# Expert rows split into keys and values, the values gathered 8 tokens x 16 experts at a time and summed by 32-column products

## The chip, the core and the metric

One core of a Trainium2 chip runs the whole program. The metric is the device time of one execution in microseconds (us). The kernel before took 1836.81 us, the median of three runs between 1828.66 and 1837.27.

## The reference

The program computes two blocks on 256 tokens of width 1024, all in float32. The first block has differential attention beside a Mamba2 scan, a norm, and a feed-forward layer of retrieved experts. The second has two layers, a gated recurrence and a sparse attention, each with a dense MLP behind it. The change lies in the retrieved experts:

```python
def peer_ffn(h, w_query, sub_keys, expert_u, expert_v):
    ...
    def one_block(tb):
        q = (tb @ w_query).reshape(-1, PEER_HEADS, 2, PEER_HALF_DIM)
        sc = jnp.einsum('thjd,jkd->thjk', q, sub_keys).astype(jnp.float32)
        val, idx = lax.top_k(sc, PEER_TOPK)
        ...
        top_s, pos = lax.top_k(cand_s, PEER_TOPK)
        eidx = jnp.take_along_axis(cand_i, pos, axis=-1)
        g = jax.nn.softmax(top_s, axis=-1)
        act = jax.nn.gelu(jnp.einsum('thkd,td->thk', expert_u[eidx], tb), approximate=False)
        wts = (g * act.astype(jnp.float32)).astype(tb.dtype)
        return jnp.einsum('thk,thkd->td', wts, expert_v[eidx])
    ...
```

For every token and each of 8 heads, 16 of 16,384 experts are picked. An expert is a key row u and a value row v of 1024 numbers each. The token h is multiplied with the 16 keys, each dot product goes through a Gelu and is weighted with a softmax gate, and the values are summed with these weights over all 8 x 16 = 128 pairs of a head and a rank. `expert_u` and `expert_v` lie side by side in one array `peer_uv`, so that one row of 8 KB holds u and v of an expert.

## The kernel before

**Stages.** The front (to about 498 us) is the first block up to the queries. Then comes the gather stage, in which the experts are fetched and summed while the second block already runs on the first half of the tokens. Behind a short joint the rest of the second block follows, almost all of it products on TensorE (PE). Tokens lie on the 128 partitions in two token tiles.

**Slots.** The gather stage is a loop over 256 slots n, written out by hand in parallel on each engine (L1118 on PE, L1317 on GpSimd, that is POOL, L1707 on ScalarE, that is ACT, L2497 on VectorE, that is DVE). A slot is one token tile (n // 128), one head and one rank: j = n // 16 counts the heads of both tiles, 0 to 15. A slot has these steps:

- POOL issues one gather (L1330), an indirect DMA by which each of the 128 partitions receives the expert row of its token, 8 KB, 1 MB in all. The row numbers are a column of EIDX. It goes to one of eight buffers `UV`, which lie in the arrays AUX (four), CONV (three) and V (one); from slot 200 on seven are left. POOL first waits until the buffer's former slot is used up.
- DVE multiplies the u half with the tokens H2T and sums along the row: `dot(n)` (L2277), one number per partition.
- ACT does `gelu(n)` (L1560) and `weight(n)` (L1567) on one column, and writes a diagonal matrix of the 128 weights, DIAG (L1575).
- PE adds the v half, weighted: `weigh_value(n)` (L951 to L960) multiplies eight 128x128 chunks of v with the diagonal and accumulates in PSUM, transposed, model dimension on the partitions, tokens on the columns. A product in float32 is two PE instructions, so a slot has 16. Its last product frees the buffer.
- For 46 odd slots (143 to 149, 169 to 251) DVE does this sum instead: `add_value` (L2280 to L2289) adds weight times v into ACC, and `add_vector_sum` (L1112) brings ACC into PSUM once, at slot 254.

`add_ffn` (L2291) adds the sum, gated, to the residual stream X at the end of each token tile.

**Beside the slots.** DVE picks the experts of a head two heads ahead (`pick_keys`, `pick_pairs`, `pick_experts`, L2207 to L2261: a top 16 of each key half, a top 16 of the pairs, their row numbers) and finishes the gates. From slot 128 on PE works on the second block for token tile 0, placed by slot number: rec_in at 143 to 150, rec_out at 168 to 171, up0 at 178 to 193, down0 at 194 to 209, att_in at 216 to 222, the attention at 223 to 251, and att_out at 253, 254, 255 and behind the loop. Each such step is `tile2` (L962 on), 32 PE instructions with one weight tile of 1 MB. After the loop come the mean and variance of token tile 1 and then up1, the first large group of products, which opens the block of PE work that ends the kernel.

**Queues.** SyncE (SP) streams the weight tiles in a fixed order into four ring slots, and into three more that take the place of gather buffers late in the stage; a tile is loaded when the tile that held its slot is used up. Each of the 16 DMA engines carries the packets of SP's loads and of POOL's gathers. Later SP also loads the 16 heads' attention bias for 128 tokens, 2,048 rows of 1 KB (2 MB in all). PSUM banks 4 to 7 are handed out in a fixed cycle by a list of jobs, JOBS; an engine that opens a bank waits until the bank's last job was read.

## Time and profile before

| | |
|---|---|
| median of three runs | 1836.81 us (1828.66 to 1837.27) |
| span of the profiled execution | 1839.3 us |
| PE busy | 1668.4 us, 91% of the span |
| DVE busy | 925.1 us, 50% |
| ACT busy | 568.1 us, 31% |
| POOL busy | 338.7 us, 18% |
| moved by DMA | 563.18 MB, 306 GB/s on the mean |

The profile is of one execution, 2.5 us longer than the median. A busy share is a mean over the span, and the stages differ: which resource is out must be read by stretches. Line numbers are those of the kernel before; "out<-in" names the arrays that an instruction writes and reads, and a releaser is the instruction or transfer that ended a wait.

### The profile page before, as it was taken

How to read it: one execution, taken by the hardware profiler on the slowest of the kernel's cores; microseconds unless marked ns; L12 is line 12 of the kernel's file. 1: busy time of each engine (PE TensorE's matmuls, PEld its weight loads, DVE VectorE, ACT ScalarE, POOL GpSimd, SP SyncE). 2: the span in 40 equal slices, each digit the busy share in tenths (PEclk: the TensorE clock that was granted, in tenths of full speed). 3: DMA queues.
4: the chain of work that ended last, by engine and by line, in shares of the span. 5: the costliest groups of instructions: out<-in, count | busy, mean ns of one | idle time of the engine just before them, and what ended most of it. 6: DMA issues, size and time to landing. Idle time of an engine off the chain costs nothing.

```text
span 1839.3 us, 30829 instructions
## 1 busy us (share of the span) xinstructions
PE 1668.4 (91%) x12436; PEld 1576.8 (86%) x12436; DVE 925.1 (50%) x2354; ACT 568.1 (31%) x1534; POOL 338.7 (18%) x319
## 2 busy tenths in 40 slices
PE   4999999999979888878897899777699999999998
PEld 4887878888979888877897899777689999989998
DVE  5643565551475566666977764469643210231200
ACT  0112225830244443534564321235513110131100
POOL 0100000000133444445332312126300000020000
PEclk9999999999989999989999999888899999999999
DMA  9863357354198999999999999999867988755883
GB/s 398 355 252 110 121 121 253 130 224 144 73 390 344 420 420 420 417 418 421 416 420 408 421 420 409 421 384 380 341 253 251 334 293 293 260 188 205 284 298 137
DMA packets 85453, 563.18 MB, mean 306 GB/s; under 512 B 8848, under 2 KB 17584, under 8 KB 17984
## 3 DMA queue, kind: packets, MB, share of 16 engines
q0 software_dynamic: 39776, 289.46, 38.6%
q1 hardware_dynamic: 37856, 247.66, 36.4%
q10 hardware_dynamic: 7680, 24.11, 4.1%
q8 instruction: 98, 1.61, 0.4%
q14 instruction: 43, 0.35, 0.1%
HBM read 556.96 MB, written 4.23 MB: 305 GB/s over the span
## 4 chain that ended last, share of the span: by engine, by line
PE 69%; DMA 14%; DVE 7%; ACT 5%; issue 4%; POOL 1%; another core or an unknown queue 0%; SPq 0%; ACTq 0%; DVEq 0%; POOLq 0%
PE PS L979 30%; PE PS L672 18%; PE PS L958 8%; DMA AUX<-in_peer_uv_dram,SCR 4%; DMA V<-in_peer_uv_dram,SCR 4%; DMA CONV<-in_peer_uv_dram,SCR 4%; DMA ring<-in_stream_dram 3%; DVE PROJ L2277 2%; PE PS L743 2%; PE PS L718 1%; PE PS L874 1%; PE PS L907 1%; ACT PROJ L1575 1%; ACT L1560 1%; DVE SCR L2214 1%
## 5 line engine op out<-in xcount | busy, mean ns | idle before, releaser
L958 PE MATMUL PS<-PROJ,AUX 128*128 128x128 f32 x1712 | 225.2, 291 | 69.2 <-ACT PROJ L1575 69.2
L958 PEld LDWEIGHTS PS<-PROJ,AUX 128*128 128x128 f32 x1712 | 213.5, 204 | 77.4 <-ACT PROJ L1575 77.0
L979 PE MATMUL PS<-H,ring 128*128 128x128 f32 x2272 | 263.4, 277 | 4.1 <-DMA ring<-in_stream_dram 2.2
L979 PEld LDWEIGHTS PS<-H,ring 128*128 128x128 f32 x2272 | 259.7, 194 | 5.2 <-issue 4.3
L672 PE MATMUL PS<-H,ring 128*128 128x256 f32 x1056 | 235.6, 383 | 0.0
L1330 POOL DMA_INDIRECT AUX<-in_peer_uv_dram,SCR x124 | 139.1, 1121 | 477.8 <-PE PS L958 247.0
L672 PEld LDWEIGHTS PS<-H,ring 128*128 128x128 f32 x1056 | 201.6, 192 | 29.4 <-issue 2.1
L958 PE MATMUL PS<-PROJ,CONV 128*128 128x128 f32 x1248 | 164.9, 292 | 37.6 <-ACT PROJ L1575 37.4
L979 PE MATMUL PS<-PROJ,ring 128*128 128x128 f32 x1664 | 192.8, 276 | 3.2 <-DMA ring<-in_stream_dram 3.2
L979 PEld LDWEIGHTS PS<-PROJ,ring 128*128 128x128 f32 x1664 | 189.6, 193 | 5.0 <-DMA ring<-in_stream_dram 3.9
L958 PEld LDWEIGHTS PS<-PROJ,CONV 128*128 128x128 f32 x1248 | 157.6, 207 | 41.6 <-ACT PROJ L1575 41.3
L2277 DVE CUSTOM_DVE_ANT_0 PROJ<-AUX,PROJ 128x1024 f32<-128x1024 f32 x124 | 150.2, 1223 | 57.9 <-DMA AUX<-in_peer_uv_dram,SCR 54.1
L2277 DVE CUSTOM_DVE_ANT_0 PROJ<-CONV,PROJ 128x1024 f32<-128x1024 f32 x99 | 120.4, 1222 | 71.6 <-DMA CONV<-in_peer_uv_dram,SCR 71.4
L1330 POOL DMA_INDIRECT CONV<-in_peer_uv_dram,SCR x99 | 118.1, 1193 | 177.6 <-PE PS L958 105.0
L1560 ACT ACTIVATE small<-small 128x1 f32<-128x1 f32 x256 | 50.9, 199 | 284.2 <-DVE small L2277 279.4
L2396 DVE TENSOR_TENSOR X<-PS,X 128x256 f32<-128x256 f32 x32 | 13.5, 423 | 182.4 <-PE PS L979 182.4
L979 PE MATMUL PS<-PROJ,AUX 128*128 128x128 f32 x896 | 103.1, 275 | 0.0
L979 PEld LDWEIGHTS PS<-PROJ,AUX 128*128 128x128 f32 x896 | 101.5, 192 | 0.7 <-issue 0.5
L1575 ACT ACTIVATE PROJ<-con,small 128x128 f32<-128x128 f32 x210 | 84.4, 402 | 19.5 <-ACT small L1567 0.4
L1339 POOL TENSOR_TENSOR PROJ<-PROJ 128x256 f32<-128x256 f32 x12 | 8.7, 725 | 418.5 <-ACT PROJ L1604 418.5
L979 PE MATMUL PS<-H,AUX 128*128 128x128 f32 x736 | 84.1, 275 | 0.0
L672 PE MATMUL PS<-PROJ,ring 128*128 128x256 f32 x384 | 83.3, 379 | 0.0
(373 smaller groups left out, 2107.5 us busy)
## 6 DMA issues: line engine op xcount, KB each, us to landing
ring<-in_stream_dram SPq DMA_DIRECT2D x177, 1024.0 KB
AUX<-in_stream_dram SPq DMA_DIRECT2D x51, 1024.0 KB, 4.9
AUX<-in_ada_dram POOLq DMA_DIRECT2D x16, 1024.0 KB, 9.7
PROJ<-in_ada_dram ACTq DMA_DIRECT2D x4, 1024.0 KB, 20.0
AUX<-in_ada_dram SPq DMA_DIRECT2D x4, 1024.0 KB, 20.3
AUX<-in_stream_dram ACTq DMA_DIRECT2D x4, 1024.0 KB, 9.6
PROJ<-in_stream_dram ACTq DMA_DIRECT2D x3, 1024.0 KB, 38.4
bias_skewed<-AUX ACTq DMA_DIRECT2D x1, 3072.0 KB, 42.2
```

Of the source, the lines that this page charges most:

```text
L672: mm = pe.matmul(acc(n, c), w[:, k, c * P:(c + 1) * P], src[:, g * DC + k, :], start=(g == 0 and k == 0 and (c == 0 or groups == 1)), stop ...
L718: mm = pe.matmul(PS[:, t, c * TOK:(c + 1) * TOK], w[:, k, c * P:(c + 1) * P], H[:, k, :], start=(k == 0 and c == 0), stop=(k == DC - 1), s ...
L743: mm = pe.matmul(acc(n, c), H[:, k, c * P:(c + 1) * P], w[:, k, :], start=(k == 0), stop=(k == DC - 1))
L874: mm = pe.matmul(o[:, c * P:(c + 1) * P], w[:, k, c * P:(c + 1) * P], MIX[:, k, us(u)], start=(k == 0), stop=(k == DC - 1))
L907: mm = pe.matmul(o[:, c * P:(c + 1) * P], w[:, k, c * P:(c + 1) * P], H[:, k, us(u)], start=(k == 0), stop=(k == DC - 1))
L958: mm = pe.matmul(y_chunk(t, c), UV[b][:, D + c * P:D + (c + 1) * P], DIAG[turn % ND], start=(k == 0 and c % 4 == 0), stop=(k == SPT - 1), ...
L979: mm = pe.matmul(acc2(u, n)[:, c * P:(c + 1) * P], w[:, k, c * P:(c + 1) * P], src, start=(g == 0 and k == 0 and (c == 0 or groups == 1)), ...
L1330: pool.indirect_dma_start(out=UV[b], out_offset=None, in_=io["peer_uv"], in_offset=bass.IndirectOffsetOnAxis(ap=EIDX[:, n // SPT, n % SPT: ...
L1560: act.activation(GEL[:, n % 16:n % 16 + 1], DOT[:, n % 16:n % 16 + 1], ACT.Gelu).then_inc(S("gelu_ready"), 1)
L1575: act.activation(DIAG[turn % ND], ident, ACT.Copy, scale=W16[:, col:col + 1]).then_inc(S("diag_ready"), 1)
L2214: did(dve.max_index(x[:, half:half + 8], v[:, half:half + 8], r))
L2277: dve.tensor_tensor_reduce(PRODS[n % 2], UV[b][:, 0:D], H2T[:, n // SPT, :], 1.0, 0.0, ALU.mult, ALU.add, DOT[:, n % 16:n % 16 + 1]).then_ ...
```

## The change

Keys and values are gathered apart. The 8 KB rows of `peer_uv` are read as two rows of 4 KB each, u at 2e and v at 2e + 1, and each of the eight buffers becomes two half buffers. GATHERS lists the 512 gathers: in slot n the keys of n, then the values of slot n - 16, one head earlier; in the first head of each token tile there are no values, and the last head's 16 values follow behind the tile's last keys. A key buffer is free after its dot (which now writes its products into that buffer), a value buffer after the product that reads it; 16 half buffers are in turn, 14 from slot 200 on.

A gather of values no longer has one expert for each of 128 tokens but all 16 experts of a head for 8 tokens. For that VIDX holds the row numbers in that order: DVE spreads a head's 128 x 16 numbers against a pattern (KEYS_SPREAD), PE multiplies them with a constant (`spread_keys`), and DVE copies the result out (`value_keys`). The weights take the same way once per head: one Gelu of 16 columns on ACT, gates spread and `weights` on DVE, `spread_weights` on PE, and `place_weights` on DVE, which sets the weights of 8 tokens into the right 8 of 32 columns. Then `add_values` sums four gathers at a time: each is the moving operand of two products with 512 columns, its weights the 32 stationary columns, and the four gathers go to the four column quarters of the array, each to its own 32 rows of PSUM. So the sum has tokens on the partitions. At the end of a token tile ACT copies it out (`y_out`, two instructions), PE turns it by eight transposes (`value_columns`), and `add_ffn` reads the result.

The one-column Gelu and weight steps, the diagonals, DVE's 46 value sums and `add_vector_sum` go. At the end the last att_out tile, the last four value groups and the sum of squares for mlp1 alternate on PE, and DVE does all four residuals of att_out and the norm of mlp1 before `add_ffn(1)`. Some small constants are set up in the front, and a few loads share semaphores. The core of the diff:

```diff
+def plan_gathers():
+    out = []
+    for n in range(TT * SPT):
+        out.append(("u", n))
+        if n // TOPK % HEADS:
+            out.append(("v", n - TOPK))
+        if n % SPT == SPT - 1:
+            out += [("v", n - TOPK + 1 + i) for i in range(TOPK)]
+    return out
...
-BY_VECTOR = [n for n in range(TT * HEADS * TOPK) if n % 2 and (143 <= n < 151 or 168 <= n < 252)]
...
+        HALF_BUFFERS = [home[:, D * i:D * (i + 1)] for home in UV for i in range(2)]
+        ROWS_OF_UV = io["peer_uv"].rearrange("e (j d) -> (e j) d", j=2)
...
+        def gather_done(e, gather):
+            kind, n = gather
+            e.wait_ge(S("dot_ready" if kind == "u" else "value_added"), n + 1)
...
+            def spread_weights(j):
+                o = open_bank(pe, ("vw", j))
+                pe.wait_ge(S("weights_spread"), j + 1)
+                made(pe.matmul(o[:, 0:TOPK], flat(SPREAD[j % 2]), OF_EIGHT, start=True, stop=True), ("vw", j))
+            def add_values(m):
+                j, q = m // TOPK, m % TOPK // 4
+                u = j // HEADS
+                if q == 0:
+                    wait_taken(pe, ("vw", j))
...
+                for i in range(2):
+                    for s in range(4):
+                        if i == 0:
+                            landed(pe, ("v", m + s))
+                        mm = pe.matmul(y_half(u, i)[32 * s:32 * s + 32, :], PLACED[j % 2][:, s, q, :],
+                                       buffer(("v", m + s))[:, 512 * i:512 * (i + 1)],
+                                       start=(j % HEADS == 0 and q == 0), stop=(j % HEADS == HEADS - 1 and q == 3), skip_group_check=True)
+                        if i == 1:
+                            mm.then_inc(S("value_added"), 1)
+            def value_columns(u):
+                for q in range(2):
+                    o = open_bank(pe, ("yt", u, q))
+                    pe.wait_ge(S("y_copied"), 2 * u + q + 1)
+                    for c in range(4):
+                        mm = pe.transpose(o[:, c * P:(c + 1) * P], H2T[:, u, (4 * q + c) * P:(4 * q + c + 1) * P], ident)
+                    made(mm, ("yt", u, q))
...
-                if n in TENSOR_TURN:
-                    weigh_value(n)
+                if k == 1 and j % HEADS:
+                    spread_weights(j - 1)
...
+                if k % 4 == 3 and j % HEADS:
+                    add_values(TOPK * (j - 1) + k - 3)
+                if n % SPT == SPT - 1:
+                    spread_weights(j)
+                    if n == SPT - 1:
+                        for q in range(4):
+                            add_values(TOPK * j + 4 * q)
+                if n == SPT:
+                    value_columns(0)
...
+            add_values(SLOTS_ALL - TOPK)
             tile2(0, "att_out", 3)
+            add_values(SLOTS_ALL - TOPK + 4)
+            square_sum(0, "mlp1")
+            add_values(SLOTS_ALL - TOPK + 8)
+            add_values(SLOTS_ALL - TOPK + 12)
+            value_columns(1)
             o = open_bank(pe, ("mean", 1))
...
+            for gather in GATHERS:
+                kind, n = gather
+                b = BUFFER_OF[gather]
...
+                if n % TOPK == 0 and kind == "v":
+                    wait_taken(pool, ("vi", n // TOPK))
...
-                if LAP[n]:
-                    pool.wait_ge(S(f"uv_used{b}"), LAP[n])
+                if LAP[gather]:
+                    gather_done(pool, BEFORE[gather])
+                if kind == "u":
+                    at = EIDX[:, n // SPT, n % SPT:n % SPT + 1]
+                else:
+                    j, q, s = n // TOPK, n % TOPK // 4, n % 4
+                    at = VIDX[:, TOPK * j + 4 * s + q:TOPK * j + 4 * s + q + 1]
                 pool.indirect_dma_start(
-                    out=UV[b], out_offset=None, in_=io["peer_uv"],
-                    in_offset=bass.IndirectOffsetOnAxis(ap=EIDX[:, n // SPT, n % SPT:n % SPT + 1], axis=0),
+                    out=HALF_BUFFERS[b], out_offset=None, in_=ROWS_OF_UV,
+                    in_offset=bass.IndirectOffsetOnAxis(ap=at, axis=0),
                 ).then_inc(S(f"uv_landed{b}"), 16)
...
+            def gelu(j):
+                act.wait_ge(S("dot_ready"), TOPK * (j + 1))
+                act.activation(GEL[j % 2], DOT[j % 2], ACT.Gelu).then_inc(S("gelu_ready"), 1)
+            def y_out(u):
+                act.wait_ge(S("value_added"), SPT * (u + 1))
+                for i in range(2):
+                    act.activation(H2T[:, u, 512 * i:512 * (i + 1)], y_half(u, i), ACT.Copy).then_inc(S("y_copied"), 1)
...
+            def value_keys(j):
+                wait_made(dve, ("vi", j))
+                taken(dve.tensor_scalar(VIDX[:, TOPK * j:TOPK * (j + 1)], bank(("vi", j))[:, 0:TOPK], 2.0, 1.0, ALU.mult, ALU.add), ("vi", j))
...
+                landed(dve, ("u", n))
...
+                dve.tensor_tensor_reduce(u, u, H2T[:, n // SPT, :], 1.0, 0.0, ALU.mult, ALU.add, DOT[j % 2][:, k:k + 1])\
+                    .then_inc(S("dot_ready"), 1)
+            def weights(j):
+                dve.wait_ge(S("gelu_ready"), j + 1)
+                settle()
+                dve.tensor_tensor(SPREAD[j % 2], GATES_SPREAD[j % 2], over(GEL[j % 2], 8), ALU.mult).then_inc(S("weights_spread"), 1)
+            def place_weights(j):
+                wait_made(dve, ("vw", j))
+                if j >= 2:
+                    dve.wait_ge(S("value_added"), TOPK * (j - 1))
...
-                if n - 2 in VECTOR_TURN:
-                    add_value(n - 2)
                 if k == 0:
+                    if j % HEADS:
+                        weights(j - 1)
                     gates(j)
+                if k == 2 and j % HEADS:
+                    place_weights(j - 1)
...
+            for t in range(4):
+                residual2(0, "att_out", t)
+            rms2(0, "mlp1", "mlp_g", 8)
             add_ffn(1)
```

## Rows read from the trace of the kernel before

**Rows 1.** The page's forty slices: DMA share in tenths, and GB/s.

```profile
DMA  9863357354198999999999999999867988755883
GB/s 398 355 252 110 121 121 253 130 224 144 73 390 344 420 420 420 417 418 421 416 420 408 421 420 409 421 384 380 341 253 251 334 293 293 260 188 205 284 298 137
```

**Rows 2.** Stretches: us, busy PE/PEld/DVE/ACT/POOL, granted clock, DMA share, GB/s.

```profile
498.00:604.00 106.00, 94.84 (x764) 92.57 (x763) 69.78 (x188) 44.69 (x131) 41.97 (x38) 0.95 0.93 364
604.00:863.00 259.00, 220.94 (x1704) 211.41 (x1704) 169.38 (x415) 110.56 (x337) 111.50 (x97) 0.96 1.01 419
863.00:1200.00 337.00, 295.78 (x2517) 290.91 (x2516) 224.21 (x516) 130.56 (x335) 94.69 (x86) 0.97 1.01 417
1200.00:1332.00 132.00, 97.70 (x740) 93.11 (x739) 99.20 (x215) 62.34 (x178) 53.05 (x40) 0.86 0.94 371
1357.00:1839.00 482.00, 471.66 (x4131) 465.64 (x4131) 103.44 (x286) 75.79 (x189) 19.36 (x23) 0.99 0.73 259
```

**Rows 3.** Timeline, DVE and PE: start us, duration us, instruction [idle before <-releaser].

```profile
860.18 1.23 DVE L2277 CUSTOM_DVE_ANT_0 PROJ<-CONV,PROJ 128x1024 f32<-128x1024 f32 x1 [1.29 <-DMA CONV<-in_peer_uv_dram,SCR]
...
1331.53 3.74 PE L979 MATMUL PS<-PROJ,ring 128*128 128x128 f32 x32
1332.18 1.22 DVE L2277 CUSTOM_DVE_ANT_0 PROJ<-V,PROJ 128x1024 f32<-128x1024 f32 x1 [1.22 <-DMA V<-in_peer_uv_dram,SCR]
...
1342.25 1.95 PE L958 MATMUL PS<-PROJ,V 128*128 128x128 f32 x16
...
1357.23 13.80 PE L979 MATMUL PS<-H,ring 128*128 128x128 f32 x96 [1.08 <-DVE H L2334]
```

**Rows 4.** Timeline, PE: eight products of 64 columns, then eight of 128.

```profile
1312.15 0.66 PE L1108 MATMUL PS<-PROJ,AUX 128*64 128x128 f32 x8
1312.73 1.16 PE L1100 MATMUL PS<-PROJ 128*128 128x128 f32 x8
```

**Rows 5.** Groups by line, shape: count | busy us, mean ns | idle before.

```profile
L1330 POOL DMA_INDIRECT AUX<-in_peer_uv_dram,SCR x124 | 139.1, 1121 | 477.8 <-PE PS L958 247.0 <-DVE SCR L2261 177.8 <-DVE PROJ L2286 45.4
...
L1330 POOL DMA_INDIRECT CONV<-in_peer_uv_dram,SCR x99 | 118.1, 1193 | 177.6 <-PE PS L958 105.0 <-DVE PROJ L2286 55.0 <-issue 12.7
...
L2286 DVE SCALAR_TENSOR_TENSOR PROJ<-CONV,small,PROJ 128x1024 f32<-128x1024 f32 x20 | 26.7, 1336 | 6.7 <-ACT small L1567 6.7
...
L793 PE MATMUL PS<-CONV,con 128*128 128x512 f32 x16 | 7.4, 599 | 0.0
...
L1694 ACT ACTIVATE PROJ<-PS 128x512 f32<-128x512 f32 x12 | 7.0, 586 | 5.5 <-PE PS L1088 5.5
```

**Rows 6.** Table by stretches, columns as in rows 2: a load of small rows.

```profile
1438.00:1450.00 12.00, 12.00 (x110) 12.00 (x109) 1.28 (x3) 1.28 (x4) 1.91 (x3) 1.00 1.06 391
```

**Rows 7.** DMA issues of that load: count, KB each, median us to landing.

```profile
CONV<-bias_skewed SPq DMA_DIRECT2D x1, 2048.0 KB, 11.9
```

**Rows 8.** Timeline, POOL and DVE, columns of rows 3: gathers, a dot.

```profile
497.70 1.03 POOL L1330 DMA_INDIRECT AUX<-in_peer_uv_dram,SCR  x1 [177.81 <-DVE SCR L2261]
...
519.37 1.23 DVE L2277 CUSTOM_DVE_ANT_0 PROJ<-AUX,PROJ 128x1024 f32<-128x1024 f32 x1
519.47 1.94 POOL L1330 DMA_INDIRECT CONV<-in_peer_uv_dram,SCR  x1 [0.37 <-PE PS L958]
...
557.50 0.94 POOL L1330 DMA_INDIRECT AUX<-in_peer_uv_dram,SCR  x1 [0.30 <-issue]
...
1322.24 1.47 POOL L1330 DMA_INDIRECT V<-in_peer_uv_dram,SCR  x1 [1.00 <-PE PS L958]
```

**Rows 9.** Line L1330: what idle time before it waited for (us, times).

```profile
  PE PS L958: 374.1, 166
...
  DVE PROJ L2286: 122.2, 28
```

**Rows 10.** View of line L2277: duration ns min/median/max, first and last start us.

```profile
L2277 DVE CUSTOM_DVE_ANT_0 PROJ<-AUX,PROJ x124: 1209/1224/1264, 508.4 to 1319.1; 128x1024 f32<-128x1024 f32 x124
```

**Rows 11.** Timeline, SP's queue, columns as in rows 3.

```profile
1342.44 9.74 SPq L635 DMA_DIRECT2D ring<-in_stream_dram  x4
```

More of the change, by code:

```diff
@@ L631, in _ @@
                 elif previous(e) is None:
[L632 removed]
+                    home_done(sp, slot - SLOTS)
                 else:
@@ L1707, in _ @@
             for n in range(SLOTS_ALL):
-                gelu(n)
-                weight(n)
+                if n % TOPK == 0 and n % SPT:
+                    gelu(n // TOPK - 1)
+                if n == SPT:
+                    gelu(HEADS - 1)
+                    y_out(0)
                 if n - 1 in HALF_AT:
@@ L1799, in _ @@
             act.activation(CTOK[:, 0, :], CTOKS[0][:, 0, :], ACT.Copy).then_inc(S("first_kept"), 1)
-            for t in range(4):
-                squares_of(0, "mlp1", "att_out", t)
             squares(1, "ln2")
-            root(0, "mlp1")
             root(1, "var", EPS_COL)
```

252 lines of the change are left out of this document (139 added, 113 removed).

## The prediction

> **What bounds the kernel now.** The page's forty slices come first [rows 1]: the DMA line and the GB/s line show a plateau of about 420 GB/s at a full DMA share from slice 13 on. The table by stretches gives its edges [rows 2]. From the first gather at 498 us to the last dot at 1332 us the DMA engines are the resource that is out: 419 and 417 GB/s at a share of 1.01 in the two middle stretches, 364 GB/s in the first and 371 in the last. TensorE (PE) is busy there too, 221 of 259 us and 296 of 337, but not full. After 1357 us the DMA share falls to 0.73 and PE is busy 471.7 of 482 us: there PE is the bound. So the kernel is a front, a gather stage of 834 us at the pace of the DMA engines, a joint of 25 us, and 482 us of PE work. The change touches the stage and the joint. The front gets only a few small constant operations; the 482 us behind the joint keep work and order, and I let them move as a block. What must be worked out is when that block starts: 1357.23 us now [rows 3].
>
> **What the change takes off and cannot gain by.** Products of values fall from 16 PE instructions of 128 columns per slot to 16 of 512 columns per four slots. A 512-column instruction of that type costs 0.46 us (7.4 us for 16) [rows 5], so a group of four costs 7.4 us if its four column quarters run one after another and 1.9 us if they run side by side, against 4 x 1.95 today [rows 3]. Two halves of the array do run side by side: eight instructions of 64 columns took 0.66 us, eight full ones 1.16 us [rows 4]. No row shows four quarters. ScalarE (ACT) loses 210 diagonals and nearly all its one-column work. VectorE (DVE) loses 45 accumulating adds of about 1.3 us [rows 5], some 59 us, and gains five small operations per head, each bounded by a dot's 1.22 us [rows 10] and mostly far below it: 0 to 98 us, I take 30 since four of the five write 128 columns or fewer. None of this sets the pace where the DMA engines are full: I count it at nothing there. Its cover is the DMA queue; where the queue runs dry, in the last stretch, it can count, see C.
>
> **A. Rows of 4 KB instead of 8 KB.** The bytes stay, the packets double: 256 slots of 128 packets become 512 gathers of 128. What a packet costs beyond its bytes can be read where small rows are loaded: in 1438 to 1450 us, 391 GB/s were moved at a full share [rows 6] while 2 MB came in 2,048 rows of 1 KB [rows 7]. Against 420 GB/s that is 0.83 us lost over 128 packets per engine, 6.5 ns each. A slot has 8 more packets per engine and one more completion: 59 ns, times 256 slots 15 us, about 8 in each half of the stage. Ends: 0 if the split rows are free, 30 if a 4 KB packet loses twice as much as one of 1 KB.
>
> By the Trainium skill, "DMA: Bandwidth & Descriptors", section Specifications, transfers from 512 B up run at line rate, which would make A nothing; the stretch above shows a loss at 1 KB, so the measurement decides.
>
> **B. GpSimd (POOL) issues 512 gathers instead of 256.** With nothing to wait for, a gather takes 0.94 us and the next begins 0.30 us after it [rows 8]: a pitch of 1.24 us, 2.48 us for the two gathers of a slot, just under the 2.50 us that 1.05 MB take at 420 GB/s. But one can last 1.94 us [rows 8], with means of 1.12 and 1.19 us by group [rows 5]. The cause can be seen: the one at 519.47 us starts 0.10 us into a dot and takes 1.94 us; the one at 557.50 follows with DVE free and takes 0.94 [rows 8]. A dot in progress holds a gather up until it ends. There is one dot per slot as before, so I take today's mean, 1.16 us: a pitch of 1.46 to 1.47 us, 2.93 us per slot, more than the 2.56 us that the DMA needs. In the first half (slots 0 to 127, hardly any other loads) POOL then sets the pace: 497.7 + 256 x 1.47 = 874 us for the last issue, landing some 4 us later (an estimate), against the dot of slot 127 at 860.2 us now [rows 3]: **+18 us**, A's first 8 included. Low end: no dot ever in the way, so the DMA paces, 8 us for packets less the 14 us that the slow start loses now ((420-364)/420 x 106): -6. High end: in every slot one gather is held for a full microsecond, 3.48 us per slot, 445 us: +87.
>
> The Trainium skill, "SBUF — State Buffer", section SBUF: two separate sides, says that whichever of the two operations starts first keeps the shared ports, so that gathers would hold up dots as well, and 512 of them more than 256. The dots say otherwise: 124 of 1209 to 1264 ns [rows 10], none stretched by half a microsecond. I count nothing for it.
>
> **C. The second half.** 863 to 1332 us moved 189 MB by the table [rows 2], 134 of them gathers and 55 weight tiles and the like; a slot takes 3.7 us, and POOL's 2.93 us fit. DMA: +8 us from A. Against it, in 1200 to 1332 us the engines moved 371 GB/s, 15 us short of 420, and POOL's gathers wait 374 us in all for PE's value products and 122 us for DVE's adds [rows 9]; a u buffer will be free right after its dot. Between 0 and 15 us come back; I take half, **-7**. New waits: DVE stands at a head's first slot for a Gelu and at its third for a PE product; the dots behind them queue, and POOL waits for the dots. I put this at nothing; its cover is a look-ahead of 16 half buffers, eight slots. If that is gone it costs 1 to 2 us per head.
>
> **D. The joint.** Now 25 us lie between the last dot's landing (1332.18) and the first up1 product (1357.23), because att_out and the last value sums come after it [rows 3]. Afterwards the 16 value gathers of the last head (about 20 us) follow the last u gather, and att_out, its residuals and the norm of the first token tile run under them. Behind the last landing remain one value group (1.9), two ACT copies of 0.59 [rows 5], eight transposes (1.2, as eight full products [rows 4]) and the sums, mean and variance of the second tile, which today fill at most the 13 us from the last value product's end (1344.2) to 1357.2 and share them with att_out; I take 11 of those. That is some 15 us: **-10**, ends -8 and -12. But the four ring tiles that SP loads from 1342 us now [rows 11] are released by att_out and so move in among those last gathers: four times 2.5 us, 0 to 10, I take **+7**. PE idles before the block and starts it at a lower granted clock (0.86 in 1200 to 1332 us, 0.99 behind [rows 2]): 0 to 5, I take **+3**.
>
> **Sum.** 18 + 8 - 7 - 10 + 7 + 3 = +19 us. The profiled execution spans 1839.3 us and the median of the runs is 1836.8, 2.5 less; 1839.3 + 19 - 2.5 gives **1856 us**.
>
> **Rivals.** (1) *POOL takes the DMA engines' place for good.* If gathers and dots fall into step so that each slot pays a full microsecond, B is +87 and the sum +88: 1925 us. For it: both follow one rhythm then. Against it: today's mean delay is 0.22 us. (2) *The quarters do not overlap* and PE becomes the bound in the slots with a weight tile: 3.7 [rows 3] + 1.9 = 5.6 us against 5.1 for the DMA, some 45 slots (up0, down0, att_in and others), +20 us on top: 1876 us. Against it: the halves overlap. (3) *Faster: buffers that are freed apart keep the DMA queue full.* Place: the first and last stretch. B at its low end (-6), in the second half +8 and all of the 15 us back, -10 in the joint with the ring tiles and the clock at nothing: -23 us, 1814 us. It decides from the point where POOL's pitch stays under 1.28 us, so that the DMA and not POOL paces. Against it: 1.16 + 0.30. (4) *No change:* the ends of B and C cancel the rest: 1837 us. (5) *The fixed cost of a gather shows*: if 256 more gathers cost their 1.24 us in the open, +317 us, 2154 us. Against it: the last gather was issued 10 us before its dot [rows 3, 8], so gathers overlap.
>
> The Trainium skill, "DMA: Bandwidth & Descriptors", section Anatomy of one DMA, gives each DMA a fixed cost of about 2 us; by it rival 5 would be +512 us. The trace does not bear it out as a price in the open, since a slot now takes 2.5 to 2.8 us with about ten us in flight.
>
> **How the numbers follow.** Forecast (+9 to +45 us) 0.52; rival 1 0.13; rival 2 0.05; rival 5 0.02; rival 4 0.16; rival 3 0.12. Slower by over 0.5% is the forecast with rivals 1, 2 and 5: 0.72; within 0.5% (9 us, about what a measurement of this kernel can tell from no change) 0.16; faster 0.12. The range takes in rival 4, half of rival 3 and the lower part of rival 1: 1822 to 1905 us; the likeliest case alone spans 1846 to 1882.
>
> **What would show it.** Right: in the first half gathers follow each other at 1.4 to 1.5 us with hardly a wait in front, and the stretch to slot 127 falls below 419 GB/s; the last value landing lies at 1350 to 1375 us; the up1 block starts 15 to 18 us behind it and lasts 482 us. A is right if a gather-only stretch at a full share moves some 410 GB/s. Wrong: POOL waiting for PE or DVE in the first half; value groups of 7 us; up1 starting before 1348 us; or a block behind the joint that is longer or shorter than 482 us, which nothing here foresees.

## The result

The changed kernel takes 1873.16 us, the median of four runs (1869.71 to 1878.64); the kernel before takes 1837.04 us beside it. The ratio is 1.0206 (95% interval 1.0178 to 1.0234): 36 us slower by the medians, 38 by the ratio. The profiled execution spans 1873.6 us against 1839.3 us, 34.3 us more; the lines below come from it.

The page's forty slices of the changed kernel, DMA share in tenths and GB/s, against [rows 1]:

```profile
DMA  9863366354379999999999999999977988855884
GB/s 399 361 235 105 136 127 256 133 205 138 143 299 407 409 386 398 395 400 392 321 389 411 415 414 364 413 403 332 391 280 248 336 294 295 282 183 203 287 296 137
```

The plateau of 420 GB/s is gone. From slice 12 on, counted from 0, the share stands at 9 as before, but the slices reach 386 to 415, with holes in slices 19 (321), 24 (364) and 27 (332); slice 11 has 299 at a share of 7. The page's line for the queue that carries the gathers (packets, MB, share of 16 engines' span), of the changed kernel and then of before:

```profile
q0 software_dynamic: 76640, 289.47, 39.6%
```

```profile
q0 software_dynamic: 39776, 289.46, 38.6%
```

The same bytes hold the 16 engines for 0.396 x 1873.6 = 742 us instead of 0.386 x 1839.3 = 710 us, 32 us more.

The table by stretches of the changed kernel, columns as in [rows 2]; the first three lines have the same bounds, the fourth ends at the last landing and the fifth begins at up1:

```profile
498.00:604.00 106.00, 67.41 (x376) 47.13 (x376) 79.98 (x219) 22.17 (x48) 72.62 (x64) 0.81 0.91 351
604.00:863.00 259.00, 158.19 (x529) 44.70 (x530) 165.96 (x409) 23.80 (x44) 202.14 (x184) 0.78 1.01 396
863.00:1200.00 337.00, 264.24 (x1872) 200.41 (x1870) 190.87 (x483) 47.24 (x88) 180.73 (x165) 0.86 0.99 390
1200.00:1381.00 181.00, 131.19 (x801) 76.20 (x801) 92.64 (x246) 33.20 (x80) 112.54 (x104) 0.85 0.98 380
1394.00:1873.00 479.00, 469.09 (x4133) 463.30 (x4132) 101.57 (x278) 76.26 (x190) 19.38 (x23) 0.99 0.73 253
```

In 498 to 863 us TensorE (PE) is busy 29% less and ScalarE (ACT) 70% less; where the DMA engines were full, neither had set the pace. GpSimd (POOL) is busy 202 of 259 us, and the DMA engines move 396 and 390 GB/s where they moved 419 and 417.

The timeline of the changed kernel at the marks of [rows 3]: VectorE (DVE) at the dots of slots 128 and 255, SP's load of the ring tiles, then PE in the joint:

```profile
878.29 1.22 DVE L2398 CUSTOM_DVE_ANT_0 AUX<-AUX,PROJ 128x1024 f32<-128x1024 f32 x1 [18.66 <-DMA AUX<-in_peer_uv_dram,SCR]
...
1349.22 1.23 DVE L2398 CUSTOM_DVE_ANT_0 V<-V,PROJ 128x1024 f32<-128x1024 f32 x1 [1.30 <-DMA V<-in_peer_uv_dram,SCR]
...
1350.16 14.99 SPq L690 DMA_DIRECT2D ring<-in_stream_dram  x4
...
1358.14 2.41 PE L1032 MATMUL PS<-AUX,PROJ 128*32 128x512 f32 x16
...
1382.03 1.43 PE L1032 MATMUL PS<-AUX,PROJ 128*32 128x512 f32 x3
...
1394.18 8.02 PE L1064 MATMUL PS<-H,ring 128*128 128x128 f32 x54
```

The dot of slot 128 comes 15.4 us later than before (878.3 against 862.8), though the first gather starts 3.3 us earlier (494.4 against 497.7); the last dot comes 17.0 us later, up1 37.0 us later, and the block behind it is 2.7 us shorter (479.4 against 482.1). So the first half lost 15, the second half up to its last dot another 1.6, and the way from the last dot to up1 grew from 25 to 45 us. That last step is longer because 16 gathers of values, 8.4 MB, still follow the last dot; by the DMA records the last of them lands at 1381 us. From there to up1 it is 13 us, against 25 before.

### The profile page after: what moved, and what is told of

Its sections match the earlier page's. It is cut to its first block, busy times and chain, and to the rows that moved or that the text cites. A ratio compares the mean times of both kernels' runs of the same rounds, so it can differ in the third digit from the quotient of the medians.

```text
span 1873.6 us, 25203 instructions
## 1 busy us (share of the span) xinstructions
PE 1561.4 (83%) x10164; PEld 1238.4 (66%) x10164; DVE 890.1 (48%) x2384; ACT 342.2 (18%) x807; POOL 606.1 (32%) x575
## 4 chain that ended last, share of the span: by engine, by line
PE 58%; DMA 17%; POOL 12%; DVE 7%; issue 5%; ACT 1%; SPq 0%; DVEq 0%; POOLq 0%
PE PS L1064 27%; PE PS L727 17%; DMA V<-in_peer_uv_dram,SCR 7%; DMA CONV<-in_peer_uv_dram,SCR 7%; POOL CONV L1437 6%; POOL AUX L1437 5%; PE PS L1032 3%; DMA AUX<-in_peer_uv_dram,SCR 2%; PE PS L929 2%; PE PS L798 1%; POOL V L1437 1%; PE PS L773 1%; DVE AUX L2398 1%; DMA ring<-in_stream_dram 1%; DVE CONV L2398 1%
## 5 line engine op out<-in xcount | busy, mean ns | idle before, releaser
L1437 POOL DMA_INDIRECT AUX<-in_peer_uv_dram,SCR x248 | 273.4, 1102 | 376.8 <-DVE SCR L2374 177.8
L1032 PE MATMUL PS<-AUX,PROJ 128*32 128x512 f32 x496 | 197.2, 740 | 80.6 <-DVE PROJ L2413 42.2
L1032 PE MATMUL PS<-CONV,PROJ 128*32 128x512 f32 x396 | 188.4, 812 | 76.2 <-DMA CONV<-in_peer_uv_dram,SCR 74.7
L1437 POOL DMA_INDIRECT CONV<-in_peer_uv_dram,SCR x198 | 218.0, 1101 | 73.6 <-issue 64.9
L1064 PEld LDWEIGHTS PS<-PROJ,ring 128*128 128x128 f32 x1664 | 190.4, 194 | 13.3 <-issue 12.1
L2398 DVE CUSTOM_DVE_ANT_0 AUX<-AUX,PROJ 128x1024 f32<-128x1024 f32 x124 | 149.8, 1221 | 94.5 <-DMA AUX<-in_peer_uv_dram,SCR 94.3
L2398 DVE CUSTOM_DVE_ANT_0 CONV<-CONV,PROJ 128x1024 f32<-128x1024 f32 x99 | 120.3, 1224 | 115.8 <-DMA CONV<-in_peer_uv_dram,SCR 115.7
L1064 PE MATMUL PS<-PROJ,AUX 128*128 128x128 f32 x896 | 103.1, 275 | 0.0
L1064 PEld LDWEIGHTS PS<-PROJ,AUX 128*128 128x128 f32 x896 | 101.5, 192 | 0.7 <-issue 0.5
L1032 PE MATMUL PS<-V,PROJ 128*32 128x512 f32 x132 | 83.4, 780 | 21.4 <-DMA V<-in_peer_uv_dram,SCR 21.3
L1064 PEld LDWEIGHTS PS<-H,AUX 128*128 128x128 f32 x736 | 83.1, 192 | 0.0
```

The costliest lines, as they stand in the source:

```text
L1032: mm = pe.matmul(y_half(u, i)[32 * s:32 * s + 32, :], PLACED[j % 2][:, s, q, :], buffer(("v", m + s))[:, 512 * i:512 * (i + 1)], start=(j ...
L1064: mm = pe.matmul(acc2(u, n)[:, c * P:(c + 1) * P], w[:, k, c * P:(c + 1) * P], src, start=(g == 0 and k == 0 and (c == 0 or groups == 1)), ...
L1437: pool.indirect_dma_start(out=HALF_BUFFERS[b], out_offset=None, in_=ROWS_OF_UV, in_offset=bass.IndirectOffsetOnAxis(ap=at, axis=0),).then_ ...
L2398: dve.tensor_tensor_reduce(u, u, H2T[:, n // SPT, :], 1.0, 0.0, ALU.mult, ALU.add, DOT[j % 2][:, k:k + 1])\
```

## The experiments

Every kernel ran beside the kernel before on the same chip, and each ratio is against that. The table puts the stretches side by side, read from the starts of the dots in each trace (us; "0 to 32" is from the dot of slot 0 to that of slot 32; "land" is the last landing of a gather). Each row is one profiled execution, a few us off its median: from the changed kernel to a_short_dots the row loses 41 us, the medians 35.

| kernel | 0 to 32 | 32 to 127 | 127 to 143 | 143 to 208 | 208 to 255 | to land | land to end | ratio (interval) |
|---|---|---|---|---|---|---|---|---|
| before | 95.0 | 256.8 | 42.8 | 262.8 | 166.4 | -0.4 | 507.6 | 1 |
| changed | 86.0 | 265.4 | 60.3 | 270.4 | 165.8 | 31.9 | 492.5 | 1.0206 (1.0178 to 1.0234) |
| b_split4k | 99.8 | 266.3 | 45.6 | 277.2 | 165.8 | -0.4 | 505.2 | 1.017 (1.0146 to 1.0193) |
| a_short_dots | 72.8 | 260.4 | 48.1 | 267.7 | 157.8 | 31.7 | 492.7 | 1.001 (0.9988 to 1.0033) |
| a_short_ends | 72.7 | 265.1 | 49.8 | 272.9 | 166.6 | 31.1 | 492.3 | 1.0119 (1.0097 to 1.0142) |
| a_psum1 | 85.4 | 259.7 | 57.9 | 268.1 | 166.5 | 31.5 | 492.7 | 1.0182 (1.0157 to 1.0207) |
| a_psum2_ring | 86.4 | 259.7 | 58.0 | 264.7 | 165.7 | 22.2 | 492.9 | 1.0121 (1.0101 to 1.0141) |
| a_ring_late | 85.4 | 264.6 | 59.6 | 268.6 | 166.5 | 22.7 | 491.5 | 1.015 (1.0127 to 1.0173) |

Within the old order of gathers, and within the new one, stretches compare one by one. Between the two orders only sums do: in 0 to 32 the new order has 16 gathers of values less to bring (8.4 MB, 20 us at 420 GB/s), and it brings them in 127 to 143 and, for the second tile, behind slot 255.

Three theories were on trial first. P: POOL's pitch is what costs, 512 issues that dots hold up. Q: the packets of 4 KB are what costs. R: it is the new order and the waits between the engines. S came later: DVE is the bound where only keys are gathered.

**Splitting the gathers alone.** b_split4k keeps the kernel before and splits each gather:

```diff
-                pool.indirect_dma_start(
-                    out=UV[b], out_offset=None, in_=io["peer_uv"],
-                    in_offset=bass.IndirectOffsetOnAxis(ap=EIDX[:, n // SPT, n % SPT:n % SPT + 1], axis=0),
-                ).then_inc(S(f"uv_landed{b}"), 16)
+                for half, rows in ((0, EIDX), (1, VIDX)):
+                    pool.indirect_dma_start(
+                        out=UV[b][:, D * half:D * half + D], out_offset=None, in_=ROWS_OF_UV,
+                        in_offset=bass.IndirectOffsetOnAxis(ap=rows[:, n // SPT, n % SPT:n % SPT + 1], axis=0),
+                    ).then_inc(S(f"uv_landed{b}"), 16)
...
```

> The kernel before, with every gather issued as two gathers of 128 rows of 4 KB, the key half and then the value half, into the two halves of the same buffer; the order of the slots, the dots, the diagonals and the sums stay as they were. Both theories expect it to be slower: P and Q put the dot of slot 128 some 12 to 18 us behind 862.8 us, and the end 15 to 40 us behind before, since packets and issues are both doubled. The later joint of the changed kernel is not in it: the last landing to the first up1 product should stay at 25 us. If the new order of gathers and the waits between engines (theory R) are what costs, it is within 9 us of before.

Measured: 1868.34 us, ratio 1.017, some 31 us slower. Its table by stretches in the first half:

```profile
604.00:863.00 259.00, 211.84 (x1619) 202.30 (x1617) 165.90 (x411) 107.20 (x325) 195.95 (x183) 0.95 1.02 400
```

400 GB/s and 196 us of POOL, nearly as in the changed kernel, with the old sums and the old order. So the split by itself can cost most of what the change costs. It doesn't show that the new order costs nothing: here the loss lies in 32 to 127 (9.6 us) and 143 to 208 (14.4 us), and the changed kernel, which loses in other places too, gains behind the last landing. Nor does the run tell whether it is the packets or the issues.

**Issues without small packets.** b_two64 keeps rows of 8 KB and gives each gather to two instructions of 64 partitions:

```diff
+                for half, k in ((0, n % SPT), (P // 2, (n ^ 1) % SPT)):
+                    pool.indirect_dma_start(
+                        out=UV[b][half:half + P // 2, :], out_offset=None, in_=io["peer_uv"],
+                        in_offset=bass.IndirectOffsetOnAxis(ap=EIDX[0:P // 2, n // SPT, k:k + 1], axis=0),
...
```

> The kernel before, with every gather issued as two gathers of 64 partitions, rows of 8 KB as before: GpSimd issues 512 gathers, the DMA engines still carry 128 packets of 8 KB per slot. The second gather takes the row numbers of the other slot of its pair for tokens 0 to 63, so the experts of tokens 64 to 127 are wrong rows of the same number and size; nothing is left out of the time. Theory P (GpSimd's pitch): the split of the gathers costs time because GpSimd issues twice as many, at 1.40 to 1.47 us each. If a gather of 64 rows holds GpSimd as long as one of 128 (0.94 us alone), the dot of slot 128 comes 12 to 18 us later than the 862.8 us of before, packets of more than 1.3 times their usual length rise from 0.3% to over 1% in 604 to 863 us, and the whole is 12 to 30 us slower. Theory Q (packets of 4 KB are what costs): the packets stay, so at most 3 us slower. If a gather of 64 rows turns out to take well under 0.9 us, both expect no change.

Measured: 2264.9 to 2327.4 us, over 400 us slower, which neither theory foresaw. Its table by stretches, and the view of its gather line (duration in ns: min, median, max):

```profile
604.00:863.00 259.00, 177.62 (x1158) 165.16 (x1158) 107.30 (x252) 72.86 (x221) 122.26 (x118) 0.87 1.02 275
```

```profile
L1331 POOL DMA_INDIRECT AUX<-in_peer_uv_dram,SCR x248: 883/889/1912, 497.9 to 1729.3; - x124
```

The DMA engines are full at 275 GB/s: over the gather stage a packet of 8 KB takes 487 ns in the median instead of 312. So the run says nothing for or against either theory; a gather to half of the partitions is slow by itself (last section). It does show that 64 rows hold POOL for 0.89 us, hardly less than the 0.94 us of 128.

**Dots out of the way.** a_short_dots is the changed kernel with short dots:

```diff
-                dve.tensor_tensor_reduce(u, u, H2T[:, n // SPT, :], 1.0, 0.0, ALU.mult, ALU.add, DOT[j % 2][:, k:k + 1])\
+                dve.tensor_tensor_reduce(u[:, 0:64], u[:, 0:64], H2T[:, n // SPT, 0:64], 1.0, 0.0, ALU.mult, ALU.add, DOT[j % 2][:, k:k + 1])\
```

> The changed kernel, with dots over 64 of the 1024 columns only: the rest of each key product is left out. All gathers, value sums and waits stay. Theory P: without a dot of 1.2 us in its way each gather takes 0.94 us, the pitch falls from 1.40 in 604 to 863 us to 1.24 us, the DMA queue stays filled, packets of more than 1.3 times their usual length fall from 1.8% to under 0.7%, and the time falls by 15 to 30 us against the changed kernel. Theory Q: the DMA engines are full with packets of 4 KB whatever GpSimd does, so the time stays within 5 us of the changed kernel. The last dot's own length is worth about 1 us.

Measured: 1838.01 us, ratio 1.001. The whole loss is gone, more than theory P asked for. The table by stretches and the gather queue's line:

```profile
498.00:604.00 106.00, 74.00 (x395) 47.26 (x395) 47.64 (x240) 22.28 (x48) 71.37 (x76) 0.86 1.01 402
604.00:863.00 259.00, 163.70 (x564) 47.74 (x562) 76.48 (x405) 24.89 (x46) 180.41 (x191) 0.81 1.03 410
863.00:1200.00 337.00, 275.11 (x1962) 211.15 (x1962) 121.29 (x530) 49.58 (x93) 156.54 (x162) 0.85 1.01 402
```

```profile
q0 software_dynamic: 76640, 289.47, 39.9%
```

Theory Q falls: the small packets are still there (0.399 x 1832.6 = 731 us of engine time, 21 more than before) and the kernel is as fast as before. But a short dot does two things: it no longer holds a gather, and it leaves DVE free. Most of the gain sits in three stretches of the table: 0 to 32 (13 us), 127 to 143 (12 us) and 208 to 255 (8 us). A hold that is the same in every slot would have spread it evenly. So the next two runs part hold from load.

**The hold alone.** In the trace of the changed kernel, gathers that start inside a dot wait for its end: of those that start with more than 0.3 us of the dot left, the median ends 0.81 us behind it. The few that start inside an operation with one operand in PSUM don't (four of 0.95 us at L2596). a_psum1 uses that: the first tile's tokens go to two PSUM banks, and the dots read them there.

```diff
+                if n == 11:
+                    for i in range(2):
+                        act.wait_ge(S(f"job_taken{i}"), BEFORE_WINDOW[i])
+                        wait_taken(act, ("h2", i))
+                    for i in range(2):
+                        act.activation(PS[:, 4 + i, :], H2T[:, 0, 512 * i:512 * (i + 1)], ACT.Copy).then_inc(S("first_kept"), 1)
...
+                tokens = H2T[:, n // SPT, :]
+                if 16 <= n < SPT:
+                    tokens = PS[:, 4:6, :].rearrange("p b n -> p (b n)")
...
-                dve.tensor_tensor_reduce(u, u, H2T[:, n // SPT, :], 1.0, 0.0, ALU.mult, ALU.add, DOT[j % 2][:, k:k + 1])\
+                dve.tensor_tensor_reduce(u, tokens, u, 1.0, 0.0, ALU.mult, ALU.add, DOT[j % 2][:, k:k + 1])\
```

> The changed kernel, with the tokens of the first token tile copied once into two PSUM banks and the dots of slots 16 to 127 reading them there instead of from SBUF; in return the small PE jobs of that half take turns in two banks instead of four. Nothing is left out. Theory P1 (a gather is held by a VectorE operation that reads two operands from SBUF, not by any long VectorE operation): the dots last about as long (1.1 to 1.4 us), but the gathers of the first half take 0.94 to 0.97 us instead of 1.10, GpSimd's pitch falls to 1.25 us, the dot of slot 128 comes 12 to 20 us earlier than 878.3 us, and the whole is 10 to 20 us faster than the changed kernel's 1873. Theory P2 (any dot of 1.2 us holds a gather, whatever it reads): gathers stay at 1.10 us, no gain. Theory S (the short dots gained because VectorE was free, not because of the gathers): no gain either, since VectorE is as busy as before.

Timeline of a_psum1, DVE and POOL:

```profile
702.44 1.22 DVE L2416 CUSTOM_DVE_ANT_0 CONV<-PS,CONV 128x1024 f32<-128x1024 f32 x1
703.01 0.93 POOL L1444 DMA_INDIRECT AUX<-in_peer_uv_dram,SCR  x1 [0.30 <-issue]
```

Its table by stretches:

```profile
604.00:863.00 259.00, 166.43 (x546) 46.10 (x544) 168.61 (x412) 23.79 (x44) 180.99 (x192) 0.79 1.03 410
```

Its groups of the dots, by where the tokens lie (PROJ in SBUF, PS in PSUM; mean ns behind the comma):

```profile
L2416 DVE CUSTOM_DVE_ANT_0 AUX<-PROJ,AUX 128x1024 f32<-128x1024 f32 x68 | 82.6, 1223 | 79.7 <-DMA AUX<-in_peer_uv_dram,SCR 79.6
...
L2416 DVE CUSTOM_DVE_ANT_0 AUX<-PS,AUX 128x1024 f32<-128x1024 f32 x56 | 67.3, 1220 | 18.1 <-DMA AUX<-in_peer_uv_dram,SCR 16.8 <-issue 1.2
```

The gather at 703.01 us starts in the middle of a dot and takes 0.93 us. In 604 to 863 us POOL spends 181 us on 192 gathers, 0.94 us each, where the changed kernel spent 202 on 184, 1.10 each; the DMA engines move 410 GB/s with the same packets. So P1 holds in its mechanism and P2 falls: this dot holds a gather while both of its operands lie in SBUF, and not with one in PSUM, though it lasts 1.22 us either way. The size fell short of P1, which asked for 10 to 20 us: slots 32 to 127 gain 5.8 us, and the whole is 7 us faster than the changed kernel by the medians and 4 by the ratios, whose intervals overlap. Slots 0 to 32 gain nothing.

a_psum2_ring does the same for slots 132 to 207 of the second tile and, with a_ring_late's edit (below), holds back the weight tiles:

> As the run before, and the second token tile's tokens are copied into the same two banks behind dot 127, for the dots of slots 132 to 207; the later dots read SBUF. Also the first up1 weight tile and those behind it are loaded only after the last value gather. Nothing is left out. If the hold is what costs in both halves and the weight tiles delay the last landing: 10 to 20 us for the first half, some 10 for two thirds of the second, 8 for the tiles, so 1833 to 1848 us, about even with the kernel before (1836) and 25 to 40 us faster than the changed kernel. If in the second half the waits between engines set the pace, only the first half and the tiles gain: 1848 to 1856.

Measured: 1855.83 us, ratio 1.0121. It lies at the upper end of the second range, not in the first. Against the kernels whose second half is as in the changed one, slots 143 to 208 gain 3 to 6 us (264.7 against 268.1 to 270.4), so the hold is real in both halves; "to land" gains 9.7 us. From the dot of slot 128 to that of 143 it takes 34.7 us, as in the changed kernel, though its dots from slot 132 on hold nothing: something else keeps the turn between the token tiles slow.

b_psum1 is the control, the same PSUM dots (slots 32 to 127) in the kernel before:

> The kernel before, with the dots of slots 32 to 127 reading the tokens from PSUM in the same way. Nothing is left out. It is the control: here GpSimd issues one gather of 8 KB rows per slot and waits for free buffers, so a held gather should cost nothing: gathers fall from 1.16 to about 0.95 us in that half, and the time stays within 4 us of before. If it gains more than 6 us, held gathers cost the kernel before as well, and the price that the change pays for its second gather is smaller than thought.

Measured: 1834.96 us, ratio 1.0001 (0.9984 to 1.0018). The stretch:

```profile
604.00:863.00 259.00, 220.72 (x1700) 211.47 (x1699) 171.62 (x416) 114.02 (x345) 91.98 (x97) 0.95 1.01 420
```

POOL's 97 gathers fall from 111.5 us [rows 2] to 92.0, and nothing is gained: where POOL waits for free buffers, a held gather is free.

**The load.** a_short_ends shortens the dots only where keys are gathered with few or no values between them:

```diff
+                w = 64 if n < 32 or 128 <= n < 144 else D
-                dve.tensor_tensor_reduce(u, u, H2T[:, n // SPT, :], 1.0, 0.0, ALU.mult, ALU.add, DOT[j % 2][:, k:k + 1])\
+                dve.tensor_tensor_reduce(u[:, 0:w], u[:, 0:w], H2T[:, n // SPT, 0:w], 1.0, 0.0, ALU.mult, ALU.add, DOT[j % 2][:, k:k + 1])\
```

> The changed kernel, with dots over 64 of 1024 columns in slots 0 to 31 and 128 to 143 only (48 of 256): there the rest of the key product is left out, everywhere else the dots are whole. These are the stretches in which keys are gathered with few or no values between them. Theory S (VectorE is the bound there: the dots of a key-only stretch come as fast as gathers of 0.5 MB, and queue behind VectorE's other work): the dot of slot 32 comes some 13 us earlier and the 15 slots behind slot 128 take 25 us instead of 34.7, so 18 to 25 us of the 35 us that short dots gained everywhere. Theory P (held gathers, spread evenly over the slots): 48 of 256 slots bring 19% of 35 us, 5 to 8 us.

Measured: 1853.46 us, ratio 1.0119, 16 to 20 us under the changed kernel from 48 of 256 slots, at the lower end of the 18 to 25 that theory S asked. In the table 0 to 32 falls by 13.3 us, all of it in slots 0 to 15, and 127 to 143 by 10.4; from the dot of slot 128 to that of 143 it takes 25.0 us, as S foresaw. Short dots hold no gather either, but at the turn a_psum2_ring has shown that the hold is not it. What DVE does there shows in the changed kernel's table by stretches, one line from the start and three from the turn:

```profile
550.00:560.00 10.00, 10.00 (x88) 6.88 (x87) 9.72 (x33) 0.77 (x2) 4.62 (x4) 1.00 0.42 151
...
878.00:900.00 22.00, 9.33 (x42) 7.81 (x40) 21.21 (x61) 3.79 (x5) 17.43 (x16) 0.60 1.01 392
900.00:920.00 20.00, 7.33 (x34) 7.28 (x34) 18.91 (x48) 4.51 (x7) 14.80 (x12) 0.50 0.89 300
920.00:940.00 20.00, 20.00 (x178) 18.44 (x178) 16.10 (x52) 3.21 (x6) 4.61 (x5) 1.00 0.89 316
```

At the turn DVE is busy 21.2 of 22 and 18.9 of 20 us. The 16 keys of a head are half a megabyte each, 20 us of DMA at 420 GB/s, but DVE needs 16 x 1.22 = 19.5 us for the dots and has the picks of a later head and the norm of the first tile in the same queue: 34.7 us for slots 128 to 143. At the start it is the same, as the gather of the keys of slot 15 and their dot show:

```profile
515.07 0.93 POOL L1437 DMA_INDIRECT CONV<-in_peer_uv_dram,SCR  x1 [0.30 <-issue]
...
538.52 1.22 DVE L2398 CUSTOM_DVE_ANT_0 CONV<-CONV,PROJ 128x1024 f32<-128x1024 f32 x1
```

These keys landed at 521.8 us by the trace and waited 17 us for DVE, which had no idle time before the dot: a held gather can't be what delays it. Behind DVE stands POOL, as two gathers in the changed kernel's timeline show (idle time before the instruction in brackets):

```profile
554.47 1.14 POOL L1437 DMA_INDIRECT AUX<-in_peer_uv_dram,SCR  x1 [10.88 <-PE PS L1032]
...
935.18 0.93 POOL L1437 DMA_INDIRECT AUX<-in_peer_uv_dram,SCR  x1 [14.47 <-PE PS L1032]
```

Both wait for a value product, and that stands behind PE's in-order work: at the start the spreading of the row numbers, which waits 4 us for DVE's picks, and the query tiles, at the turn rec_in, which waits for the norm. While POOL stands, the DMA queue runs dry (0.42 in 550 to 560 us), and as POOL has no time to spare afterwards, it isn't made up. In the kernel before each slot brought 1 MB, 40 us per head. Two lines of its table, at the start and at the turn:

```profile
550.00:560.00 10.00, 10.00 (x88) 10.00 (x87) 7.47 (x16) 4.43 (x13) 3.48 (x3) 0.96 0.56 173
...
920.00:940.00 20.00, 20.00 (x182) 20.00 (x181) 19.41 (x51) 11.55 (x22) 3.75 (x4) 1.00 1.01 420
```

At the turn DVE is as busy and the DMA engines stay full. The hole at the start, though, is not new: it was there before the change as well.

**The weight tiles in the joint.** a_ring_late is the changed kernel with one wait more on SP's queue:

```diff
+                if e == EARLY:
+                    landed(sp, ("v", SLOTS_ALL - 1))
                 sp.dma_start(weights(e), io["stream"][TILE0[name] + i]).then_inc(S(f"tile_landed{slot}"), 16)
```

> The changed kernel, with one more wait on the sync engine's queue: the first up1 weight tile and the tiles behind it are loaded only when the last gather of values has landed. If the four ring tiles that are now loaded in 1350 to 1365 us, among the last value gathers, delay those by their own 10 us (4.2 MB), the last value product ends some 8 to 10 us earlier than 1383.5 us, and the whole is 6 to 10 us faster than the changed kernel. If up1 then waits for its own tiles, the gain is given back: within 4 us. If the last landing does not come earlier, GpSimd's issue and not the shared DMA engines set it: no change.

Measured: 1865.44 us, ratio 1.015, 8 to 10 us under the changed kernel. Its timeline, SP and PE:

```profile
1373.04 1.93 SPq L692 DMA_DIRECT2D ring<-in_stream_dram  x4
...
1373.48 1.43 PE L1034 MATMUL PS<-AUX,PROJ 128*32 128x512 f32 x3
...
1385.33 11.96 PE L1066 MATMUL PS<-H,ring 128*128 128x128 f32 x96
```

The last value product ends at 1374.9 instead of 1383.5 us, and up1 starts 8.9 us earlier with its tiles there in time. Among the last gathers the four tiles had cost some 9 us.

**The joint alone.** b_joint gives the kernel before an order like the changed kernel's: att_out one slot earlier and ahead of the last sums, the first tile's norm first on ACT and DVE, the second tile's mean and variance between up1 tiles.

```diff
-                if n >= 253:
-                    tile2(0, "att_out", n - 253, ready=None if n > 253 else lambda k: wait_taken(pe, ("ot", 0, k // 2)))
-            tile2(0, "att_out", 3)
+                if n >= 252:
+                    tile2(0, "att_out", n - 252, ready=None if n > 252 else lambda k: wait_taken(pe, ("ot", 0, k // 2)))
+            weigh_value(253)
+            square_sum(0, "mlp1")
+            weigh_value(254)
+            add_vector_sum()
+            weigh_value(255)
+            tile2(0, "up1", 0, ready=normed(0, 3))
...
```

> The kernel before, with only the order of the joint changed, after the pattern of the changed kernel: att_out starts one slot earlier and runs ahead of the last three value sums, ScalarE and VectorE finish the first token tile's norm before they turn to the second tile, and the mean and variance of the second tile go between the first up1 tiles. Nothing is left out, gathers and sums stay as before. If the joint's gain in the changed kernel (12 us less from the last landing to up1) comes from this order, up1 starts some 5 us earlier than 1357.2 us, since TensorE then works through the 6 us that it now mostly idles, and the time falls by 3 to 6 us. If it came from the value sums being shorter, no change (within 3 us).

Measured over twelve runs: 1829.64 us against 1832.68, ratio 0.998 (0.9966 to 0.9995). The timeline of its PE:

```profile
1326.66 14.46 PE L979 MATMUL PS<-PROJ,ring 128*128 128x128 f32 x128
...
1348.77 3.74 PE L979 MATMUL PS<-H,ring 128*128 128x128 f32 x32
```

The four att_out tiles run in one piece, and up1 starts at 1348.8 us, 18.6 us behind the last landing instead of 25.4. Some of that is given back: the next up1 tile is 0.3 us away, but a later one waits 2 us for ACT. So some 7 of the 12 us that the changed kernel gains there come from the order. Of the kernels here this is the fastest, 3 us faster than before: a part of the change that pays, without the part that costs.

## Why the prediction was right in sign and half the size

The forecast was 1856 us, 19 us slower; it came to 1873, within the range and within what the likeliest case spans. Point by point:

- **The bound.** Right: the DMA plateau went, and the block behind the joint moved as a block (479.4 us against 482.1).
- **A, the packets: the mechanism right, the size near.** 15 us forecast. The gather queue's engine time grew by 21 us in a_short_dots, where the queue hardly runs dry, and a_psum1 moved 410 GB/s at a full share, the figure given for A.
- **B, POOL's pitch: the number right, the cause only in part.** Forecast: 256 x 1.47 = 376 us from the first gather to the last issue of the first half, +18 us. Measured: 494.4 to 868.8, 374 us, and the dot of slot 128 15.4 us later, 18.8 when counted from the first gather. The steady stretch was much as described: 1.10 us per gather, a pitch of 1.41 us, and POOL waits 1 us in all between 604 and 863. But a_psum1, without the hold, gains 8.7 us from the first dot to that of slot 128, and a_short_ends 14.4 us over the same way. The rest of the 374 us was mostly the 10.9 us at 554 us, a wait that the step didn't have: that the number came out so well is partly luck.
- **C, the second half: the step that failed.** It took +8 for packets, -7 given back, POOL's pitch as covered ("a slot takes 3.7 us, and POOL's 2.93 us fit") and the new waits "at nothing", covered by 16 half buffers. To the last dot the half took 1.6 us more, close to the forecast (+1), but that is no hit: it had 16 values fewer to gather, which still cost their 20 us afterwards. From the dot of slot 128 to the last landing, with all of them, it took 502.8 us instead of 468.9. The ring tiles of D are 9 of these 34 us, so 25 came where +1 was forecast, and that is the missing part of the sum; short dots take 21 of them out again (481.9 us in a_short_dots). An average over the half hid two things. The slots are not alike: in the first head of a tile only keys come, and there DVE is the bound. And once POOL needs 1.4 us per gather, a wait of 14 us in front of one is not made up, because what follows is no faster than the DMA engines. DVE's work had been counted at nothing where the DMA engines are full, and the last stretch was named as the only place where it could count; it counted at the start and at the turn.
- **D, the joint: the mechanism right, the sizes near.** 15 us from the last landing to up1 were forecast and 13 came; the ring tiles were put at +7 and cost 9; the clock was put at +3, and the block came out 2.7 us shorter, which no run here explains.
- **The signs.** Two of the signs of being wrong came: POOL waited 10.9 us for PE in the first half, and the block is 2.7 us shorter than 482 us. The last landing, at 1381 us, lies outside 1350 to 1375.
- **The rivals.** Rival 1 falls: the gathers of the first half took 1.10 to 1.14 us on the mean, where a microsecond more in every slot would make 1.44. Rival 4 falls by the interval of the ratio. Rival 2 falls by a line above: a full group of 16 products took 2.41 us, not 7.4. The Trainium skill, "TensorEngine Tiling (Array Packing)", section Tiling Modes, lists four independent tiles of 32 columns; the trace agrees. Rival 5 falls: 256 more gathers cost 38 us in all, not 317, so they overlap. Rival 3 has something: in a_short_dots the stretch 498 to 604 us moved 402 GB/s where the kernel before moved 364. That fits buffers that are freed apart and keep the queue fuller, as long as nothing holds POOL and DVE; no run changes that alone.

What adds up: slots 0 to 15 and the turn, where DVE is the bound, 16 to 20 us (a_short_ends). The other slots another 15 to 20 (a_short_dots less a_short_ends): 5 us in 32 to 127, 5 in 143 to 208 and 9 in 208 to 255 by the table. In the first two the hold alone was worth as much (a_psum1, a_psum2_ring); in 208 to 255 no run parts hold from load. The ring tiles 8 to 10. Against them the joint behind the last landing gave some 12 and the block 3. Packets of 4 KB cost 21 us of engine time, but little of it remains in the end: from the first gather to the last landing a_short_dots, with all of them, takes 845.3 us and the kernel before 834.1, and the ring tiles are some 9 of these 11 us. What stays open: the 9 us in slots 208 to 255, and how much of the wait at 554 us is PE's order rather than DVE.

## What to carry to other kernels

Before splitting a stream of transfers, look at which engine each half feeds, stretch by stretch and not on average: an order that first brings only the half that one engine works on makes that engine the bound, and a later stretch with the other half doesn't give it back. A queue that has lost its reserve turns every wait into time; check whether the issuing engine can still run faster than the transfers. And what is loaded for the next stage goes behind the last transfer of this one when the next stage can still get it in time.

## What the runs showed of the hardware

- A gather issued by POOL waits for a DVE operation whose two operands both lie in SBUF (1.10 us on the mean instead of 0.94), and not for one of the same 1.22 us with an operand in PSUM. The runs show it for this one operation, an f32 product with a sum. The Trainium skill, "SBUF — State Buffer", section Summary: rules for kernel authors, names two SBUF inputs of the VectorE operation, while the GpSimd one reads SBUF, as a condition of the block; the trace agrees, and by a_psum1 the PSUM operand is a way out. It says that the second to issue is blocked; here the dots of the changed kernel last 1.22 us as before [rows 10], with twice the gathers.
- A gather to 64 neighbouring partitions moves its bytes at about two thirds of the pace: 275 GB/s at a full share, 487 ns per packet of 8 KB against 312. The Trainium skill, same page, section Door 1: The DMA port swizzle, says that partitions 0 to 63 reach 8 of the 16 ports, and 64 to 127 the other 8; the run agrees in direction.
- Packets of 4 KB take 160 ns in the median against 312 for 8 KB. In 604 to 863 us 1.8% of the changed kernel's packets of 4 and 8 KB lasted over 1.3 times the usual, some of them several times, and 0.1% in a_psum1, where POOL isn't held and the rows are the same. The DMA share was 1.01 at 396 GB/s in the one and 1.03 at 410 in the other: here a busy share near 1 was no proof that the DMA engines were the bound.
